# A two-layer encoder trunk in f32: other handovers between its stages, w_o in units of four blocks, and h at other addresses

## What was changed

Nothing of the arithmetic of the products changes. What is different:

- Three tiles of padding (40, 32 and 56 floats) are declared around h_hi and h_lo.
- In the last product of an FFN the column sums are put between the steps of its second half, instead of ahead of it. The split of the next stage's first weights stands on DVE behind the update of x's last half block, not ahead; on ACT it stands ahead of the square of block 6. The second unit's split stands behind the second root.
- The table of Silu is loaded ahead of time by a one-column activation (`warm`).
- The middle begins like an FFN (`open`): pool half 0, q/k half 0, pool half 1, q/k half 1. Both q/k halves use pair 1, both pool halves pair 0. The swap copies write `acted` instead of `tmp`.
- The first half of the second unit begins with its high weights alone (`second_opens`).
- w_o comes in units of four blocks. The last unit makes the first token half of blocks 4 to 7, then the second half; x is updated and squared in pairs of half blocks.

```diff
-MID = (("pool", 0), ("w", 0), ("qk", 0), ("tail", 0), ("w", 1), ("win", 0), ("qk", 1), ...
+MID = (("open", 0), ("tail", 0), ("w", 1), ("win", 0), ("qk", 1), ...
...
-        h_hi, h_lo = sb("h_hi", [KD, T], F32R), sb("h_lo", [KD, T], F32R)
+        sb("before_h_hi", [40])
+        h_hi = sb("h_hi", [KD, T], F32R)
+        sb("before_h_lo", [32])
+        h_lo = sb("h_lo", [KD, T], F32R)
+        sb("behind_h", [56])
...
# SP
-                        for e in range(2):
-                            rows(e, w_o, layer, 4 * mh, 4, i * 512 + e * 256, 256)
+                        rows(i, w_o, layer, 4 * mh, 4, i * 512, 512)
...
# POOL, ahead of the second FFN
+            def add_outs_squares():
...
+                for hf in range(2):
+                    own = slice(hf * HT, (hf + 1) * HT)
+                    total = late_sum if hf else sq_sum[:, own]
...
+                    pool.tensor_tensor(total, sq_sum[:, own], prod[:, 0, hf, :], ALU.add).then_inc(sq_added, 1)
...
+                    pool.tensor_tensor(total, total, prod[:, 1, hf, :], ALU.add).then_inc(sq_added, 1)
...
# PE
+            def second_opens(out, ws, xs, nk):
+                seconds.step()
+                return high_then_low(out, ws, xs, nk, lambda: pe.wait_ge(second_begun, seconds.at()))
...
+            def outs_sum(hf):
...
+                for n, total in enumerate((late_sum if hf else sq_sum[:, cols(0)], late_square(0, hf), late_square(1, hf))):
+                    last = mm(ps_sum[:, hf, 0:HT], const[:, K_ONE:K_ONE + P], total, start=(n == 0), stop=(n == 2))
+                last.then_inc(sums_ready, 1)
...
+            def open_stage():
+                begin_unit()
+                unit_half(0, 0, 0, follow=True)
+                if pair_halves[0]:
...
+                    outs_sum(1)
+                unit_half(1, 0, 1, second=True)
+                unit_half(0, 1, 0, follow=True)
...
-                                           u_first + hf if n == 0 else None)
+                                           u_first + hf if n == 0 else None,
+                                           {2: lambda: column_sum(0, 0), 3: lambda: column_sum(1, 0),
+                                            6: lambda: column_sum(0, 1, again=True)}
+                                           if half and n == KD - 1 and hf else {})
...
-                        unit_half(slot, 0, 0, follow=True)
-                        unit_half(slot, 1, 1, follow=True)
+                    if kind == "open":
+                        open_stage()
+                        pf_full = 0, pair0.at(1)
+                        unit_half(1, 1, 1)
...
+                    def last_outs(w):
+                        for hf in range(2):
+                            for p in range(2):
+                                take(p)
+                                for b in (2 * p, 2 * p + 1):
+                                    last = product(acc[:, b, 0:HT], lambda a, kk: w[a][:, kk, b * P:(b + 1) * P],
+                                                   parts(m_hi, m_lo, hf), 4)
+                                done(p, last)
+                                if hf and p == 0:
+                                    outs_sum(0)
...
# ACT
+            def turn_outs(s):
+                act.wait_ge(sq_added, added.at(3))
+                square_pair(0, 0, 0)
+                square_pair(1, 1, 0)
+                added.step(KD - 1)
+                norm_root(0)
+                square_pair(0, 0, 1)
+                for q in range(KD):
+                    round_h(s, q)
+                    if q == 6:
+                        square_pair(1, 1, 1)
+                split(1)
+                norm_root(1)
+                act.activation(warm[:, 0:1], eps, ACT.Silu)
...
+                    if kind == "open":
+                        for later in range(KD, 2 * KD):
+                            round_h(1, later)
+                            if later == KD + 2:
+                                act.wait_ge(halo_ready, pf_t.at(1))
+                                pool_half(0, 0)
+                        swap(0, 1)
+                        pool_half(1, 0)
+                        split(0)
+                        swap(1, 1)
...
# DVE
+            def turn_outs(s, adds):
+                update_pair(4, 0, 0, 1)
+                update_pair(6, 1, 0, 1)
+                update_pair(4, 0, 1, 1)
+                reciprocal_root(0)
+                dve.wait_ge(sq_added, adds)
+                make_h(s, 0, lambda q: update_pair(6, 1, 1, 1) if q == 4 else None)
+                split_second()
+                reciprocal_root(1)
...
+                if before in (0, 2):
+                    split(0)
                 reciprocal_root(0)
...
-                if s != 1 and before is not None:
-                    split_second()
                 if before is not None:
                     reciprocal_root(1)
+                    split_second()
...
+                    if kind == "open":
+                        halo(0)
+                        make_h(1, 1)
+                        pair0.step(2)
...
+                        rope(0, 0, 1)
+                        split(0)
+                        rope(0, 1, 1)
```

## The program it belongs to

```python
def layer(x, c, ...):
    mod = silu(c) @ w_ada + b_ada                       # nine vectors of D
    h = rmsnorm(x, g[0]) * (1 + mod[1]) + mod[0]
    x = x + 0.5 * mod[2] * (silu(a) * b) @ w_down1      # a, b = split(h @ w_up1)
    h = rmsnorm(x, g[1]) * (1 + mod[4]) + mod[3]
    z = h @ w_in             # pool 512, q 512, k 512, v 512, g 512, gates 2 x 1024
    pool_y = trailing means of z_pool (windows 2, 4, 8, 16), minus the token, mapped and scaled
    ret_y  = silu(z_g) * groupnorm(retention(rope(z_q), rope(z_k), z_v))
    merged = sigmoid(gate0) * (pool_y @ w_pool_out) + sigmoid(gate1) * (ret_y @ w_ret_out)
    x = x + mod[5] * (merged @ w_o)
    h = rmsnorm(x, g[2]) * (1 + mod[7]) + mod[6]
    x = x + 0.5 * mod[8] * (silu(a) * b) @ w_down2      # a, b = split(h @ w_up2)
```

## Baseline

| | |
|---|---|
| runs | 2469.05, 2470.28, 2470.87 us; median 2470.28 |
| profiled execution | 2468.64 us, its span 2466.5 us, mean granted clock of PE 0.992 |
| PE busy | 2400.9 us (97%) |
| DVE, ACT, POOL busy | 1428.8 (58%), 661.4 (27%), 230.3 us (9%) |
| DMA | 279.95 MB, 114 GB/s in the mean |
| chain that ended last | PE 91%, DVE 4%, ACT 3%, DMA 1% |

### One profiled run, no edit

How to read it: one execution, slowest core, us unless ns; L and a number is a source line. 1 busy time by engine, 2 the same in 40 slices (tenths; PEclk the granted TensorE clock), 3 DMA queues, 4 the chain that set the end, 5 groups by cost and what they waited for, 6 DMA issues and landing times.

```text
span 2466.5 us, 41665 instructions
## 1 busy us (share of the span) xinstructions
PE 2400.9 (97%) x18493; PEld 2330.7 (94%) x18493; DVE 1428.8 (58%) x2330; ACT 661.4 (27%) x918; POOL 230.3 (9%) x242
## 2 busy tenths in 40 slices
PE   7999999899999899999999999999999998999998
PEld 2999999899999899999989999998889998999997
DVE  2786885553744678673368778736454446333333
ACT  2321122433422422122242112124332224211222
POOL 1210110200100211000021101011010011000001
PEclk9999999999999999999999999999999999999999
DMA  8455563221223355552245455432122333223322
GB/s 271 133 167 159 166 178 99 85 71 42 82 86 86 94 166 158 156 145 75 76 124 171 149 165 178 133 108 69 41 68 78 95 95 86 81 71 111 90 64 68
DMA packets 401153, 279.95 MB, mean 114 GB/s; under 512 B 10090, under 2 KB 379218, under 8 KB 400846
## 3 DMA queue, kind: packets, MB, share of 16 engines
q1 hardware_dynamic: 379027, 204.73, 28.9%
q0 software_dynamic: 18432, 67.12, 8.4%
q10 hardware_dynamic: 3515, 5.45, 0.6%
HBM read 273.86 MB, written 3.40 MB: 112 GB/s over the span
## 4 chain that ended last, share of the span: by engine, by line
PE 91%; DVE 4%; ACT 3%; DMA 1%; issue 1%; SPq 0%; POOL 0%; DVEq 0%; ACTq 0%
PE acc L501 81%; PE acc L854 4%; DVE tmp L1342 1%; ACT h_hi L953 1%; DVE rstd L1335 1%; PE acc L526 1%; PE ps_sum L718 1%; ACT w_hi L924 1%; PE ps_sum L744 1%; DMA ada_raw<-in_w_ada 1%; ACT tmp L959 0%; PE ps_mod L582 0%; PE ps_mod L599 0%; PE ps_mod L725 0%; DVE h_lo L1364 0%
## 5 line engine op out<-in xcount | busy, mean ns | idle before, releaser
L501 PE MATMUL acc<-h_hi,w_hi 128*128 128x272 f32 x3632 | 1049.8, 289 | 0.3 <-ACT prod L1130 0.3
L501 PE MATMUL acc<-h_lo,w_hi 128*128 128x272 f32 x3632 | 1046.5, 288 | 0.0
L501 PE MATMUL acc<-h_hi,w_lo 128*128 128x272 f32 x3632 | 1045.2, 288 | 0.0
L501 PEld LDWEIGHTS acc<-h_hi,w_hi 128*128 128x128 f32 x3632 | 684.4, 188 | 1.9 <-issue 0.9
L501 PEld LDWEIGHTS acc<-h_lo,w_hi 128*128 128x128 f32 x3632 | 684.0, 188 | 0.4
L501 PEld LDWEIGHTS acc<-h_hi,w_lo 128*128 128x128 f32 x3632 | 682.8, 188 | 0.0
L1253 DVE TENSOR_TENSOR w_lo<-raw,w_hi 128x2048 fp32r<-128x2048 f32 (+3 forms) x218 | 413.9, 1899 | 269.1 <-ACT w_hi L924 267.8
L924 ACT ACTIVATE w_hi<-raw 128x2048 fp32r<-128x2048 f32 (+2 forms) x224 | 360.5, 1609 | 325.0 <-PE acc L501 216.4
L501 PE MATMUL acc<-u_lo,w_hi 128*128 128x272 f32 x1408 | 405.6, 288 | 0.0
L501 PE MATMUL acc<-u_hi,w_lo 128*128 128x272 f32 x1408 | 404.7, 287 | 0.0
L501 PE MATMUL acc<-u_hi,w_hi 128*128 128x272 f32 x1408 | 404.2, 287 | 0.0
(11 more groups left out here) (201 smaller groups left out, 2423.8 us busy)
## 6 DMA issues: line engine op xcount, KB each, us to landing
raw<-in_w_up SPq DMA_DIRECT2D x176, 512.0 KB, 5.1
ada_raw<-in_w_ada POOLq DMA_DIRECT2D x128, 512.0 KB, 3.9
raw<-in_w_in SPq DMA_DIRECT2D x72, 512.0 KB, 4.6
raw<-in_w_down SPq DMA_DIRECT2D x64, 384.0 KB, 4.2
raw<-in_w_down SPq DMA_DIRECT2D x64, 320.0 KB, 3.4
raw<-in_w_o SPq DMA_DIRECT2D x32, 256.0 KB, 2.9
ada_raw<-in_w_ada SPq DMA_DIRECT2D x10, 512.0 KB, 6.4
raw<-in_w_pool_out SPq DMA_DIRECT2D x16, 256.0 KB, 2.8
```

The source lines that it names most:

```text
L501: last = mm(out, ws(a, kk), xs(b, kk), start=(kk == 0 and n == 0), stop=(kk == nk - 1 and n == 2))
```

## Measured

New time over old: 0.9862, so faster.

The changed kernel takes 2435.01 us (median of four runs, 2434.54 to 2435.55), the kernel before 2469.66 in the same session (2466.66 to 2470.87). The ratio is 0.9862, 95% interval 0.9844 to 0.9879. Forecast was 2445.1, range 2435 to 2456: the sign and most places were right, the size was 25.2 us where 34 to 35 came. The time lies 0.01 us inside the end of the range. All times are medians; one run of experiment 11, 4314 us at a granted clock of 0.80, is left out.

The account below looks back on a forecast made before the run. TensorE was taken as the bound, busy 2400.9 of 2466.5 us. Gains of 8.6 + 4.9 + 5.8 + 1.5 + 1.9 + 2.2 + 0.3 = 25.2 us gave 2445.1 us, range 2435 to 2456.

Parts of the forecast that it names:

- Addresses of h: Products reading h: pads move h_hi and h_lo to the places u reads, gaining 8.6 us over 11520 matmuls.
- if h gets u's interval: Products reading h: start-to-start interval falls from 125.3 ns to u's 124.5, priced at 0.75 ns for each matmul.
- The upper end, 11.5: Products reading h: highest gain allowed for the pads, 11.5 us, at 1.0 ns for each matmul.
- Rival 1: Products reading h: the place of h does nothing, only 16.6 us gained, time 2453.7 us; chance 0.17.
- The handovers: Where one stage hands to the next: shorter PE waits gain 16.6 us, with ends 0 and some 28.
- rival 2: Handovers: half-rate clock behind waits and what h's pace hides also come back, about 10 us more, 2435; chance 0.10.
- FFN to middle: First FFN's end to q/k head 0 swap, t starting at the column sums before: gains 4.9 and 5.8 us.
- moving the sums inside: FFN's end: column sums inside the last product's second half help start the reciprocal root 1.5 us earlier.
- Layer 0 to layer 1: Handover between layers: earlier reciprocal, moved splits and early table load together gain 1.5 us.
- the second unit's splits: Layer 0 to 1: ACT's split leaving the roundings gives 1.0 us, the new DVE order takes back 1.15.
- w_o to FFN: Handover from w_o to second FFN, T being 826.76 in layer 0 before: gains 1.9 and 2.2 us.
- Rows of w_o as units of four blocks cost nothing: In w_o: splits keep their summed length, and PE has 12 us of other work above each 1.90 + 2.29.

Follow-up runs that it names:

- experiment 11: Changed kernel with the second unit's weights split ahead of the second root behind an FFN, as before; 2436.78 us, median of three runs.
- experiment 4: Changed kernel without the three pads around h_hi and h_lo; 2447.07 us.
- experiment 1: Kernel before with the three pads alone added; 2460.49 us.
- experiment 5: No trunk kernel: TensorE alone runs products at 16 pairs of operand starting places, computation left out; 123.4 to 128.6 ns from start to start.
- experiment 2: Kernel before with pads of 0, 32 and 96 floats, so that h_lo alone moves; 2468.65 us.
- experiment 6: Changed kernel with the column sums ahead of the second half of an FFN's last product, as before; 2435.21 us.
- experiment 12: Changed kernel with DVE's first-unit split ahead of the last x updates and ACT squaring before it splits, as before; 2438.92 us.
- experiment 7: Changed kernel with w_o's last unit, its squares and sums, and the units of four blocks as before; 2439.68 us.
- experiment 9: Changed kernel with h and u stored by token half, so all their products read at 32 and 160 modulo 256 bytes; 2422.97 us.
- experiment 10: Changed kernel without the early Silu table loads; 2434.91 us.

## Review

### Why the prediction came out as it did

**Addresses of h: mechanism right, size off.** 8.6 forecast, 12.1 measured (experiment 4 against after), 12.2 by the stretches. The step that was too small is "if h gets u's interval", 125.3 to 124.5 ns: h went to 124.3, below u. Its first half now takes 123.6 ns where it took 125.6; the lone engine has 32/160 as the best place of all but one tried, and 128/128 as the worst of the four that matter. The second half gained 0.1. The upper end, 11.5, was also just too low. Rival 1 (the place does nothing) had 0.17 and fell by experiments 1, 4 and 5.

**The handovers: 16.6 forecast, 21.4 in the traces.** The places and their order of waits were right. What was wrong are sizes, in both directions. In every place the second half of h begins sooner than my steps have it, by 1.1, 1.1 and 1.8 us, and what hangs on it with it: the swap 1.75 us in each opening of the middle, the Silu 1.2 from layer 0 to 1 and about 2.0 in each w_o handover. Against that stand two costs that my sum had at nothing: 1.5 us of half clock behind the wait for k in layer 0 (experiment 4; 2.7 in the changed kernel's trace), and 1.1 us in each layer by the longer units of w_o.

The half clock of the kernel before is no gain that the sum had missed. The rows from which it starts (42.75, 43.67, 31.7 and 43.2 us) have that half clock in them already; and what lies from the first product of h on at w_o (2.3 us in layer 0, 1.1 in layer 1) was covered by DVE's chain, as experiment 2 shows. So what rival 2 named, half clock coming back on top of the steps, is not shown, and experiment 2 speaks against it. That its 2435 is the time that came is luck: it had 10 us more, laid to the clock and to what h's pace hides; the handovers gave 4.8 more, h's pace 3.5, and the last 1 us lies in no place that I can name. It is luck too that the time fell inside the range.

**FFN to middle.** 4.9 and 5.8 forecast, 5.1 and 7.6 found. By its own steps: the reciprocal was to start at t + 3.15 and does at t + 2.8; the last h_lo was to end at t + 12.0 and does at t + 11.7; half 1 was to begin at t + 18.05 and does at t + 17.0, as the second half split takes 1.22 us, not 1.78; the wait for the rotary chain was to be 2.2 us and is 1.89. The swap was to start at t + 37.85: it does at t + 36.1 in layer 1 and, with 2.7 us of half clock behind that wait, at t + 38.9 in layer 0. So the steps were 1.75 us too slow in both layers, and in layer 0 the half clock hid it. One share was misplaced: moving the sums inside gives nothing (experiment 6), all of that share is the order of x and split (experiment 12).

**Layer 0 to layer 1.** 1.5 forecast, 2.7 found. The table load is 0.58 (0.5 forecast). The order of x and split is 1.5 instead of 1.2. And the second unit's splits, for which I had set 1.0 against 1.15 and so -0.15, are worth +0.55 (experiment 11).

**w_o to FFN.** 4.1 forecast, 5.9 found, and 4.7 lost when undone: it looks right and is not. Two terms were wrong against each other. The first half of h comes as forecast (reciprocal to T + 13.1, h at T + 15.1), but half 1 was to begin at T + 29.0 and does at T + 27.2, and the Silu was to start at T + 41.3 and does at T + 39.0 (39.4 in layer 1). And "Rows of w_o as units of four blocks cost nothing" is wrong: the m stretch of the first half of k is 24.59 us instead of 24.04, with up to 0.4 us of wait for m_lo, four times in all. DVE in layer 0 there:

```profile
706.41 2.29 DVE L1369 TENSOR_TENSOR w_lo<-raw,w_hi 128x2048 fp32r<-128x2048 f32 x1 [10.68 <-ACT w_hi L1001]
710.18 0.44 DVE L1360 TENSOR_TENSOR m_lo<-prod,m_hi 128x272 fp32r<-128x272 f32 x1
```

It now splits a whole slot ahead of the last m_lo; before it split half of one, 1.23 us. I had counted PE's cover, not what stands behind the longer split on DVE.

**The chances.** The 0.94 for faster was sound. The range's low end was rival 2's number; the two undersized terms lie in the same direction, and a sum of both upper ends (11.5 and 10 more) was what the range should have reached for. The 32.1 us of waits also leave out 5.3 us for h_lo of POOL.

Open: that the pair of places acts on the interval is shown, what in the chip makes it so is not; the table of sixteen pairs follows no simple rule that I found. Why the wait for k in layer 0 is followed by half clock in some executions for twice as long as in others (2.7 us in the changed kernel's profile, 1.3 to 1.5 in those of 4, 7, 9, 10 and 11, none in 6) is open too. So is what the half clock of the kernel before cost in the openings of its middle, beyond the 0.9 us by which layer 1 was longer. The single effects (4.7, 7.4, 3.9, 1.6, 0.58 three times) sum to some 19 of 23.4 us: the parts cover one another, and which pairs do was not tried.

### What to carry to other kernels

When matmuls are back to back and still slower than the array's clock asks, measure the interval by the address of the moving operands: here a few hundred bytes of pad were worth 12 us, and laying each half out at the best of these places another 11 to 12. When you price a wait of TensorE, look at the granted clock behind it, and then at what TensorE waits for next: behind the wait for k, 2.7 us of half clock were 2.8 us of time; behind the first product of h at w_o, 1.1 us more or less of it changed nothing (experiment 2). A loss of speed and a loss of time that lie together are not yet cause and effect; a run that has one without the other settles it. A piece that moves under another piece's cover is worth nothing by itself; undo one at a time, and read the stretches as well as the time.

### What was not expected of the hardware

- f32r products of 272 columns, each with its weight load, with no other engine at work: 123.4 to 128.6 ns from start to start, by where the two moving operands start modulo 256 bytes. Places off a multiple of 16 bytes (4/132, 8/136) were the slowest, 128.6 and 127.2.
- 288 columns took 133.3 to 133.4 ns at every place tried, and 240 took 112.2 at 128/128 and 113.3 at 32/160: the gain from that move is there at 256 (118.9 to 116.7) and 272 columns, not at 288, and is a small loss at 240.
- Waits of 1 to 3 us with short work between them were followed by a granted clock of 0.50, which added 8.7 us to PE's pace in one execution of the kernel before; with waits of 0.9 to 1.9 us at w_o the clock stayed at 1.00. The Trainium skill ("TensorE: Matmul & The Clock Gate", section "HAM oscillation — how this bites in real kernels") tells of half clock behind long DMA waits that part short bursts of matmuls; here no wait in a handover was longer than 3 us, and the same wait for k (1.89 and 1.86 us) was followed by half clock in layer 0 and not in layer 1.
- Half clock cost its full price where TensorE's next work was free to go (2.7 us of it were 2.8 us of time behind the wait for k), and nothing that could be measured where TensorE went on to wait for DVE (2.3 or 1.3 us of it behind h's first block at w_o, and the Silu at T + 43.2 both times).
